# Indexer sums and late rotations of a two-block model on VectorE instead of ScalarE and GpSimd

**Trace summary.** The page is one execution under the profiler, slowest core; times in us unless marked ns, Lnnn a source line. Parts: engine busy times, 40 slices in busy tenths (PEclk is TensorE's granted clock), DMA queues, the critical chain, the costliest instruction groups (busy, mean ns, idle before and its releaser), DMA issues.

```text
span 1826.7 us, 21140 instructions
## 1 busy us (share of the span) xinstructions
PE 1769.1 (97%) x8092; PEld 1405.4 (77%) x8092; DVE 1035.3 (57%) x1287; ACT 707.3 (39%) x1094; POOL 174.2 (10%) x128
## 2 busy tenths in 40 slices
PE   7999899999999999999999999989998899999997
PEld 6887688888888878788888888756557678888886
DVE  6998664433444556654434434469846677527753
ACT  5655532321333344332212233464554444324431
POOL 0010010000001000110000004572200200000001
PEclk9999999999999999999999999999999899999998
DMA  5210332322232321232312232423211122322221
GB/s 180 70 46 28 98 106 101 118 78 93 92 118 78 123 70 53 67 113 92 127 69 92 97 122 81 144 76 110 87 46 51 66 92 100 118 70 92 100 95 46
DMA packets 28051, 164.61 MB, mean 90 GB/s; under 512 B 4511, under 2 KB 5675, under 8 KB 11596
## 3 DMA queue, kind: packets, MB, share of 16 engines
q1 hardware_dynamic: 25088, 158.11, 24.7%
q10 hardware_dynamic: 2892, 5.55, 1.0%
HBM read 156.28 MB, written 4.47 MB: 88 GB/s over the span
## 4 chain that ended last, share of the span: by engine, by line
PE 88%; DVE 8%; ACT 2%; issue 1%; POOL 1%; DMA 0%; DVEq 0%; SPq 0%; ACTq 0%; POOLq 0%
PE PS L620 27%; PE PS L622 26%; PE PS L621 26%; PE PS L726 1%; PE PS L725 1%; PE PS L727 1%; DVE W_lo L1774 1%; DVE WK L2218 1%; DVE X L2393 1%; DVE R L1759 1%; DVE SSUM L2259 1%; DVE TOP L2216 1%; DVE H_lo L1754 1%; PE PS L1005 1%; POOL ISC L1718 1%
## 5 line engine op out<-in xcount | busy, mean ns | idle before, releaser
L620 PE MATMUL PS<-H_hi,W_hi 128*128 128x512 f32 x1600 | 643.2, 402 | 23.9 <-DVE H_lo L1754 17.4
L622 PE MATMUL PS<-H_hi,W_lo 128*128 128x512 f32 x1600 | 627.0, 392 | 0.0
L621 PE MATMUL PS<-H_lo,W_hi 128*128 128x512 f32 x1600 | 626.8, 392 | 0.0
L1112 ACT ACTIVATE W_hi<-W_raw 128x2048 fp32r<-128x2048 f32 (+2 forms) x130 | 262.7, 2020 | 678.1 <-PE PS L622 678.1
L620 PEld LDWEIGHTS PS<-H_hi,W_hi 128*128 128x128 f32 x1600 | 302.7, 189 | 112.2 <-issue 43.4
L1774 DVE TENSOR_TENSOR W_lo<-W_raw,W_hi 128x2048 fp32r<-128x2048 f32 (+2 forms) x130 | 331.1, 2547 | 49.0 <-ACT W_hi L1112 48.7
L622 PEld LDWEIGHTS PS<-H_hi,W_lo 128*128 128x128 f32 x1600 | 302.2, 189 | 65.0
L621 PEld LDWEIGHTS PS<-H_lo,W_hi 128*128 128x128 f32 x1600 | 302.8, 189 | 59.9 <-issue 1.4
L620 PE MATMUL PS<-HID_hi,W_hi 128*128 128x512 f32 x640 | 250.3, 391 | 7.5 <-DVE HID_lo L1915 7.4
L621 PE MATMUL PS<-HID_lo,W_hi 128*128 128x512 f32 x640 | 249.7, 390 | 0.0
L622 PE MATMUL PS<-HID_hi,W_lo 128*128 128x512 f32 x640 | 249.6, 390 | 0.0
(11 more groups left out here) (289 smaller groups left out, 1524.6 us busy)
## 6 DMA issues: line engine op xcount, KB each, us to landing
W_raw<-in_inp SPq DMA_DIRECT2D x13, 1024.0 KB, 4.8
W_raw<-in_pw SPq DMA_DIRECT2D x11, 1024.0 KB, 4.8
W_raw<-in_gu0a SPq DMA_DIRECT2D x11, 1024.0 KB, 4.8
W_raw<-in_gu0b SPq DMA_DIRECT2D x11, 1024.0 KB, 4.8
W_raw<-in_gu1a SPq DMA_DIRECT2D x11, 1024.0 KB, 4.8
W_raw<-in_gu1b SPq DMA_DIRECT2D x11, 1024.0 KB, 4.8
W_raw<-in_gu2a SPq DMA_DIRECT2D x11, 1024.0 KB, 4.8
W_raw<-in_gu2b SPq DMA_DIRECT2D x11, 1024.0 KB, 4.8
```

Of the source, the lines that this page charges most:

```text
L620: nc.tensor.matmul(dst[:], wh, x_hi[:, k, :], start=(k == first), stop=False)
L621: nc.tensor.matmul(dst[:], wh, x_lo[:, k, :], start=False, stop=False)
L622: return nc.tensor.matmul(dst[:], wl, x_hi[:, k, :], start=False, stop=(k == last))
L1112: nc.scalar.activation(W_hi[b][:, 0:n], W_raw[b][:, 0:n], ACT.Copy).then_inc(w_hi, 1)
```

**Old kernel.**

| what | before |
|---|---|
| time, median of 3 | 1828.9 us (1828.26 to 1829.67) |
| profiled execution: time, span | 1828.5 us, 1826.7 us |
| TensorE (PE) busy | 1769.1 us, 97% |
| VectorE (DVE) busy | 1035.3 us, 57% |
| ScalarE (ACT) busy | 707.3 us, 39% |
| GpSimd (POOL) busy | 174.2 us, 10% |
| chain that ended last | PE 88%, DVE 8%, ACT 2%, issue 1%, POOL 1% |
| index scores on TensorE begin | 1174 us |
| GpSimd's sums into ISC begin, first to last | 1180.6 us to 1212.3 us |

**Reference program.**

```python
proj = hn @ w_in[l]
rq, rk, rv, rg, aq, ak, av, iq, ik, iw = split_columns(proj)
rq = apply_rope(rq...); rk = apply_rope(rk...); aq = apply_rope(aq...)
ak = apply_rope(ak...); iq = apply_rope(iq...); ik = apply_rope(ik...)
ret_out = retention(rq, rk, rv, rg)
# sparse attention, for each block of 128 queries
wi = wi * (IDX_HEADS ** -0.5 * IDX_DIM ** -0.5)
rel = jax.nn.relu(jnp.einsum('bthe,bse->bths', qib, ki))
iscore = jnp.einsum('bths,bth->bts', rel, wib)
iscore = jnp.where(causal, iscore, -inf)
_, sel = lax.top_k(iscore, 128)
# softmax(q k_sel * d**-0.5) v_sel, then concat with ret_out, @ w_out
```

**Change tried.** ScalarE keeps the relu of the index scores but no longer weights them. VectorE weights and adds them in one operation for each head (for head 0 it only multiplies), two slots behind the scores. VectorE also does the sine product and the sum of the last five rotated units (4, 5, 6, 8 and 9, two halves each) at slots 77, 85, 93, 101, 109, 117, 141, 149, 157 and 165. GpSimd keeps the rotation of the first three units and of the keys. The load of the first decay tables waits for 24 index operations instead of 21.

```diff
@@ -115,6 +115,7 @@
 KV_AT = 2 * SLOTS + 4
 INDEX_AT = [52, 54, 58, 60, 62, 64, 66, 68, 70, 72, 74, 76]
 DSA_AT, DSA_STRIDE = 84, 7
+ROPE_LATE = {SLOTS * j + 8 * i + 13: (j, i) for j in ROPE_UNITS[3:] for i in range(2)}
 ROUND_AT = [66 + 39 * r // 20 for r in range(48)]
 RV_AT = [129, 130, 177, 178]
 RET_AT = [134, 137, 140, 143, 149, 152, 155, 158, 180, 182, 184, 186, 191, 193, 195, 197]
@@ -455,7 +456,6 @@
         rg_made = sem("rg_made")
         idx_ps = sem("idx_ps")
         idx_rel = sem("idx_rel")
-        idx_w = sem("idx_w")
         isc_made = sem("isc_made")
         isc_mask = sem("isc_mask")
         top_max = sem("top_max")
@@ -545,7 +545,7 @@
             def decay(t):
 
                 if t < 2:
-                    sp.wait_ge(isc_made, 21)
+                    sp.wait_ge(isc_made, 24)
                 else:
                     sp.wait_ge(rd_made, 8 * (t - 1))
                 sp.dma_start((SQ, DEC)[t % 2][:], a["decay"][:, 2 * t:2 * t + 2, :]).then_inc(d_in[t % 2], 16)
@@ -1458,17 +1458,10 @@
                 for n in (2 * p, 2 * p + 1):
                     act.wait_ge(idx_ps, n + 1)
                     if n >= 4:
-                        act.wait_ge(isc_made, 7 * ((n - 4) // 8) + (n - 4) % 8)
-                        act.wait_ge(idx_w, n - 3)
+                        act.wait_ge(isc_made, n - 3)
                     else:
                         act.wait_ge(kv_made, 2)
                     nc.scalar.activation(buf[n % 4], AUX[n % 4][:, 0:w], ACT.Relu).then_inc(idx_rel, 1)
-                act.wait_ge(av_made, 2)
-                for n in (2 * p, 2 * p + 1):
-                    h = n % 8
-                    act.wait_ge(idx_rel, n + 1)
-                    dst = buf[n % 4] if h else ISC[:, b - 1, 0:w]
-                    nc.scalar.activation(dst, buf[n % 4], ACT.Copy, scale=IW[:, b, h:h + 1]).then_inc(idx_w, 1)
 
             def dsa_exp(n):
 
@@ -1707,25 +1700,10 @@
                     pool.wait_ge(kv_rot, 2 * i + 2)
                     nc.gpsimd.tensor_tensor(dst[:], dst[:], TSK[:, i, :], ALU.add).then_inc(kv_made, 1)
 
-            def index_sum(b):
-
-                w = P * (b + 1)
-                buf = (SQ[:, 0, 0:w], SQ[:, 1, 0:w], DEC[:, 0, 0:w], DEC[:, 1, 0:w])
-                for h in range(1, 8):
-                    n = 8 * (b - 1) + h
-                    pool.wait_ge(idx_w, n + 1)
-                    pool.wait_ge(isc_made, 7 * (b - 1) + h - 1)
-                    nc.gpsimd.tensor_tensor(ISC[:, b - 1, 0:w], ISC[:, b - 1, 0:w], buf[n % 4], ALU.add).then_inc(isc_made, 1)
-
             kv_rotated()
             rope(1)
             rope(2)
-            index_sum(1)
-            index_sum(2)
             rope(3)
-            index_sum(3)
-            for j in ROPE_UNITS[3:]:
-                rope(j)
             add_squares(MIX_POST)
             for m in range(DT):
                 add_square(FFN_PRE, At(m))
@@ -2194,9 +2172,40 @@
                 nc.vector.tensor_scalar(IW[:], AUX[1][:].rearrange("p (b n) -> p b n", b=4)[:, :, HD:HD + 8],
                                         8.0 ** -0.5 * HD ** -0.5, None, ALU.mult).then_inc(av_made, 1)
 
+            def rotated(j, i):
+
+                r = ROPE_UNITS.index(j)
+                dst = {"rq": RQK, "rk": RQK, "aq": AQ}[INP_KINDS[j]]
+                m = 4 * (INP_KINDS[j] == "rk") + 2 * (INP_KINDS[j] in INP_KINDS[:j]) + i
+                if r == 3 and i == 0:
+                    dve.wait_ge(rope_made, 6)
+                dve.wait_ge(sw_in[i], 64 * r + 64)
+                nc.vector.tensor_tensor(TS[i][:], TS[i][:], CS[:, 1, :], ALU.mult).then_inc(rope_s, 1)
+                dve.wait_ge(inp_taken, 2 * j + 1 + i)
+                dve.wait_ge(rope_s, 2 * r + 1 + i)
+                nc.vector.tensor_tensor(dst[:, m, :], dst[:, m, :], TS[i][:], ALU.add).then_inc(rope_made, 1)
+
+            def index_add(p):
+
+                b = 1 + p // 4
+                w = P * (b + 1)
+                buf = (SQ[:, 0, 0:w], SQ[:, 1, 0:w], DEC[:, 0, 0:w], DEC[:, 1, 0:w])
+                isc = ISC[:, b - 1, 0:w]
+                if p == 0:
+                    dve.wait_ge(av_made, 2)
+                for n in (2 * p, 2 * p + 1):
+                    h = n % 8
+                    dve.wait_ge(idx_rel, n + 1)
+                    if h == 0:
+                        nc.vector.tensor_scalar(isc, buf[n % 4], IW[:, b, 0:1], None, ALU.mult).then_inc(isc_made, 1)
+                    else:
+                        dve.wait_ge(isc_made, n)
+                        nc.vector.scalar_tensor_tensor(out=isc, in0=buf[n % 4], scalar=IW[:, b, h:h + 1], in1=isc,
+                                                       op0=ALU.mult, op1=ALU.add).then_inc(isc_made, 1)
+
             def index_mask(b):
 
-                dve.wait_ge(isc_made, 7 * b)
+                dve.wait_ge(isc_made, 8 * b)
                 dst = ISC[:, b - 1, b * P:(b + 1) * P]
                 nc.vector.scalar_tensor_tensor(out=dst, in0=later, scalar=-3.0e38, in1=dst, op0=ALU.mult,
                                                op1=ALU.add).then_inc(isc_mask, 1)
@@ -2275,6 +2284,10 @@
                     kv_tokens()
                 if g == 3 * SLOTS + 12:
                     nc.vector.tensor_scalar(LEFT0[:], later, -NEG, None, ALU.mult).then_inc(mask_made, 1)
+                if g in ROPE_LATE:
+                    rotated(*ROPE_LATE[g])
+                if g - 2 in INDEX_AT:
+                    index_add(INDEX_AT.index(g - 2))
                 q, r = divmod(g - DSA_AT, DSA_STRIDE)
                 if r == 2 and 0 <= q < 16:
                     dsa_max(q)
```

**Estimate beforehand.** The prediction took TensorE as the bound, waiting where VectorE falls behind. Of some 12 us of rotations behind 1210 us, 5 fill idle time, 3 are won back and 4 passed on: 1828.9 + 4 = 1833 us, range 1822 to 1841 us.

**After the run.** The edit cost 0.54% of the run time.

| what | before | after |
|---|---|---|
| time, median of 5 | 1828.9 us (1828.26 to 1829.67) | 1839.38 us (1839.13 to 1839.94) |
| ratio | | 1.0054, 95% interval 1.0043 to 1.0066 |
| span of the profiled execution | 1826.7 us | 1837.5 us |
| TensorE, VectorE busy | 1769.1, 1035.3 us | 1772.1, 1063.5 us |
| ScalarE, GpSimd busy | 707.3, 174.2 us | 695.7, 122.5 us |

The spans differ by 10.8 us. 0.5 us of it is there before anything that was changed has run: VectorE's third product into IQ starts at 1165.97 us before and at 1166.47 us after. The other 10.3 us arise in the last mixer's projection.

What follows compares the result with a forecast made beforehand.

Steps and rivals of the forecast that it cites:

- E2: A buffer, no run: probabilities of the sparse attention; the prediction had TensorE's waits there for it, 7.9 us in all.
- What bounds the kernel there: Last mixer's projection: TensorE, busy in 97% of the span, runs out of work only when another engine falls behind.
- The index work: VectorE, before the first attention job: 24 weight-and-add operations, about 14 us, replace idle time (19.6 us before the AQ products).
- The first attention job: Sparse attention, from about 1210 us: VectorE gets to it about when it does now, with work instead of a wait.
- the first stall: TensorE's longest wait for E2 at the sparse attention, 5.2 us: it stays or shrinks little.
- How much of the rotations is passed on: VectorE behind 1210 us: of some 12 us, 5 fill idle time, 3 are won back, 4 are passed on to TensorE.
- What GpSimd gives back: VectorE behind 1210 us: 3 us won back from operations that GpSimd no longer slows, an estimate priced by no row.
- The clock: Around the 5.2 us wait, clock 0.83: only the faster case (1822 us; chance of faster 0.29) had the slow clock go.

**Why the prediction had the direction right and the size too small.**

The main cause: VectorE carries out one list in order, and in the first 100 us of the sparse attention, from 1210 to 1310 us, it was busy for 88.4 us already. The 20 rotation operations (13.7 us) were put into that list, several of them right ahead of a maximum that the softmax starts from, so the maxima came later and TensorE waited for the scaled probabilities, E2. With the rotations back on GpSimd and the index work left on VectorE the kernel took 1829.4 us, level with the kernel before (1829.71 us on that chip). With the rotations alone moved it took 1836.79 us, 7.1 us more. With all of the change in place, but 24 of the 48 top-128 rounds left out (28.5 us of VectorE's work), it took 1825.16 us. So the rotations carry the loss, and the stage answers to VectorE's load. It is not shown that load alone makes the loss. With the rotations alone VectorE also waited 4.7 us for a transfer; with half the rounds it waited 3.7 us for one, and TensorE 1.3 us behind it; and the kernel before was not run with half the rounds.

- **What bounds the kernel there.** The prediction had TensorE wait for E2 where VectorE falls behind. That held: the waits for E2 rose from 7.9 to 13.8 us.
- **The index work.** It said that these operations fill time in which VectorE waits for ScalarE's raw copies, and so cost little. That held: the idle time ahead of the AQ products fell from 19.6 to 1.7 us, and with the index work alone the ratio is 1.000 (0.999 to 1.0009). Its price was too low: 20.0 us measured for about 14 us. The operations it was taken from read one input from PSUM, and such an operation took 0.69 us even while GpSimd was busy (at 1198.51 us, inside a GpSimd product of 1198.28 to 1199.58 us). The new sums read both tensors from SBUF, and GpSimd still rotated the first three units then: the sums of 256 columns took 993 and 809 ns, where 384 columns took 616 ns once GpSimd stood still.
- **The first attention job.** It said that the first stall stays or shrinks little. It grew: from 5.2 to 6.5 us with another 1.3 us wait for AQ just ahead, and the clock in 1210 to 1230 us fell from 0.83 to 0.74. VectorE reached the first maximum at 1219.50 us for 1216.09, and the first transpose came 3.4 us later; 0.5 us of both was there before the change acts. The dearer index work and four rotation operations (2.7 us) stand ahead of that maximum.
- **How much of the rotations is passed on.** This term was mis-sized. It took 12 us behind 1210 us, 5 us hidden in idle time, 3 us won back and 4 us passed on. What was passed on is 7.1 us for the rotations alone, and 10.8 us when they are added to the index work (0.3 us under the kernel before becomes 10.5 us over it). Idle time of VectorE was counted as room, but little of it was filled: from 1210 to 1310 us it fell from 11.6 to 8.6 us, by 3.0 us for the 5 us. In the changed kernel VectorE waits 2.0 us for ScalarE's raw copies and 1.2 us for a transfer of TS between 1210 and 1270 us, and work that is further down in its list can't fill that.
- **What GpSimd gives back.** The sum of 3 us was about right for the operations of before, but not its place: one weight split went from 3.35 to 2.28 us (1.1 us), the first mask from 1.09 to 0.28 us (0.8 us), and the LEFT0 operation from 1.15 to 0.21 us (0.9 us). Only the split (at 1284.56 us) lies behind 1210 us. The other two stood at 1191.60 and 1179.61 us, where VectorE still had time to spare (7.3 us idle ahead of the last AQ product). With 3.0 us filled and 1.1 us won back, about 8 of the 12 us are left to be passed on. TensorE's waits grew by 8.0 us; these are rough sums over fixed stretches, and some of the growth is the index work's, so that they meet is partly luck.
- **The clock.** It had no term in the sum. Waits of TensorE grew by 8.0 us and the span by 10.8 us. Of the remaining 2.8 us, 0.5 us was there before the change acts. The other 2.3 us go with the lower granted clock: summed over 1210 to 1330 us it fell short of full speed by 8.6 us after (0.26, 0.07 and 0.10 of 20 us) and by 5.2 us before (0.17 and 0.09), and TensorE's busy time for the same matmuls grew by 3.0 us. No run holds the clock fixed, so this part is an account and not a test.

The median of 1839.4 us lay in the range of 1822 to 1841 us, but 6.4 us over the predicted 1833 us and near the upper end.

Where in the list the rotations stand also counts. With the last eight operations moved from slots 141 to 165 to slots 166 to 176 the kernel took 1839.45 us, as slow as the change: a weight split of VectorE came 4.6 us earlier (0.95 us of it from before the change acts), and then a maximum waited behind the four rotation operations that now stood right ahead of it, and TensorE waited 2.6 us. With the same operations behind a maximum it took 1837.1 us (the kernel before 1829.57 us; 7.5 us more, with an interval that overlaps that of the change), and that wait was gone; a new 1.3 us wait came with the decay tables, whose load the later transfers had held up.

The Trainium skill says in "PSUM — Partial Sum Buffer", section "Engine vs sequencer instructions", that VectorE's queue is strictly first in, first out. The traces agree: with the rotations at slots 166 and 168, the maximum of slot 170 starts at 1332.60 us, as the second rotation (1331.99 us, 0.69 us long) ends.

**What to carry to other kernels.**

Before elementwise work is moved to a faster engine, look at that engine's busy share in the stretches where the work will land, not over the span: VectorE was 57% busy overall and over 90% busy in the three stretches from 1230 to 1290 us. Here faster operations (0.69 us each, for GpSimd's 1.28 us or more) in a nearly full in-order list cost half to four fifths of their length (7.1 and 10.8 us for 13.7 us), while the slower ones on GpSimd, which had time to spare, cost nothing; the index work, which took the place of a wait, was free. Price the moved operations by rows that read from the same memories, with the same neighbour busy. From the last two moves: whatever moves within such a list should stand behind the operation that another engine waits for, and its transfers should not hold up a load that is needed soon.

**What the runs showed of the hardware.**

VectorE and GpSimd slowed each other where both read from SBUF. In the changed kernel, VectorE's first two sums of 384 columns took 3.20 us together while GpSimd was busy, and the later pair took 1.34 us. VectorE:

```profile
1191.39 3.20 DVE L2203 SCALAR_TENSOR_TENSOR ISC<-DEC,IW,ISC 128x384 f32<-128x384 f32 x2
...
1196.68 1.33 DVE L2203 SCALAR_TENSOR_TENSOR ISC<-SQ,IW,ISC 128x384 f32<-128x384 f32 x2
...
1198.79 1.34 DVE L2203 SCALAR_TENSOR_TENSOR ISC<-DEC,IW,ISC 128x384 f32<-128x384 f32 x2
```

GpSimd, the same kernel:

```profile
1191.12 1.50 POOL L1688 TENSOR_TENSOR TS<-TS,CS 128x512 f32<-128x512 f32 x1 [5.54 <-DMA TS<-T_hid]
1192.76 1.42 POOL L1691 TENSOR_TENSOR AQ<-AQ,TS 128x512 f32<-128x512 f32 x1
```

The two slow sums end at 1193.03 and 1194.59 us, each 0.4 us behind the end of one of GpSimd's operations (1192.62 and 1194.18 us). A free one takes 0.62 us, so it looks as if each had been held up for most of GpSimd's operation. The Trainium skill describes this in "SBUF — State Buffer", section "Who interferes with whom": a VectorE instruction with two SBUF inputs contends with a GpSimd instruction that reads SBUF, and the order of issue decides which one blocks. The 3.20 us here agree with that, and so does the product into AQ with one input from PSUM, which took 0.69 us beside a busy GpSimd.

Without GpSimd beside it, a multiply alone (tensor_scalar) of 512 columns took 475 ns, and the multiply and add of the same width 750 ns. A multiply of 256 columns beside GpSimd's product at 1173.72 us (3.36 us) took 1381 ns, and one of 384 columns without it 420 ns.
